# Layer 0 recurrence with products in 64x128 and 128x64 tiles, and the sample output taken from the old state

**Profiler page.** One profiled execution on the slowest core, in us unless ns is written; L12 is line 12 of the kernel. 1 busy time (PEld: TensorE's weight loads), 2 busy tenths in 40 slices (PEclk: granted clock), 3 DMA queues, 4 the chain that ended last, 5 costly groups with the idle time before them and its releaser, 6 DMA issues.

```text
span 1416.3 us, 29674 instructions
## 1 busy us (share of the span) xinstructions
PE 1085.0 (77%) x12793; PEld 636.0 (45%) x12793; DVE 470.9 (33%) x1233; ACT 256.9 (18%) x672; POOL 127.5 (9%) x176
## 2 busy tenths in 40 slices
PE   7999999997676766757567899989766767666574
PEld 4577899553333333323334566655323333232332
DVE  3736566452221212212123462453212212122123
ACT  3223233301101011010112341111111101111011
POOL 3000499100000000000001010100000000000000
PEclk9999999989888878888888898998988978889887
DMA  9522400799999999999999156488999999999994
GB/s 335 168 104 82 113 4 4 226 426 425 428 429 429 426 429 428 429 429 429 428 426 291 55 151 230 147 358 364 426 428 429 428 429 428 429 429 429 428 426 190
DMA packets 80908, 463.51 MB, mean 327 GB/s; under 512 B 24530, under 2 KB 43228, under 8 KB 55804
## 3 DMA queue, kind: packets, MB, share of 16 engines
q1 hardware_dynamic: 79180, 456.01, 79.4%
q0 software_dynamic: 1648, 6.33, 1.7%
HBM read 455.73 MB, written 6.59 MB: 326 GB/s over the span
## 4 chain that ended last, share of the span: by engine, by line
DMA 45%; PE 45%; DVE 6%; issue 2%; ACT 1%; SPq 1%; POOL 0%; POOLq 0%; DVEq 0%; ACTq 0%
DMA slot<-in_exp_w_up 42%; PE bank L825 8%; PE bank L1357 7%; PE bank L1349 6%; PE bank L1145 4%; PE bank L1364 4%; DMA slot<-in_exp_w_down 2%; PE bank L1214 2%; PE bank L1037 2%; PE bank L1028 1%; PE bank L869 1%; PE bank L883 1%; SPq L396 1%; PE bank L795 1%; PE bank L1018 1%
## 5 line engine op out<-in xcount | busy, mean ns | idle before, releaser
L1357 PE MATMUL bank<-slot,arena 128*32 128x256 f32 x3968 | 307.5, 437 | 220.0 <-DMA slot<-in_exp_w_up 220.0
L1357 PEld LDWEIGHTS bank<-slot,arena 128*32 128x32 f32 x3968 | 131.4, 123 | 371.9 <-issue 175.5
L1551 ACT COPY arena<-bank 32x256 f32<-32x256 f32 x252 | 91.6, 364 | 634.2 <-PE bank L1364 632.0
L1349 PE MATMUL bank<-h,arena 128*32 128x256 f32 x1536 | 141.7, 521 | 20.1 <-DVE arena L1921 20.1
L1925 DVE STREAM_TRANSPOSE arena<-bank 128x256 f32<-128x256 f32 x64 | 28.8, 450 | 339.9 <-PE bank L1349 339.9
L1364 PE MATMUL bank<-slot,arena 128*32 128x256 f32 x1984 | 120.4, 384 | 4.4 <-DMA slot<-in_exp_w_down 4.4
L1349 PEld LDWEIGHTS bank<-h,arena 128*32 128x32 f32 x1536 | 66.9, 151 | 89.3 <-issue 52.1
L1412 PE MATMUL bank<-arena 128*128 128x512 f32 x128 | 72.7, 655 | 33.3 <-ACT arena L1551 22.8
L631 POOL TENSOR_SCALAR arena<-arena 128x1 f32<-128x1 f32 (+2 forms) x18 | 4.6, 255 | 1023.9 <-ACT h L1528 984.2
L1364 PEld LDWEIGHTS bank<-slot,arena 128*32 128x32 f32 x1984 | 65.1, 112 | 50.7 <-issue 6.9
L2321 DVE TENSOR_TENSOR x<-bank,x 128x512 f32<-128x512 f32 x64 | 44.1, 691 | 127.2 <-PE bank L1412 126.9
(11 more groups left out here) (419 smaller groups left out, 1251.9 us busy)
## 6 DMA issues: line engine op xcount, KB each, us to landing
slot<-in_exp_w_up SPq DMA_DIRECT2D x124, 2048.0 KB, 21.5
slot<-in_exp_w_down SPq DMA_DIRECT2D x62, 2048.0 KB, 17.0
slot<-in_w_out SPq DMA_DIRECT2D x4, 2048.0 KB, 8.7
arena<-in_exp_w_up SPq DMA_DIRECT2D x4, 2048.0 KB, 23.5
slot<-in_w_in SPq DMA_DIRECT2D x3, 2048.0 KB, 9.7
slot<-in_w_in SPq DMA_DIRECT2D x4, 1536.0 KB, 7.3
slot<-in_w_in SPq DMA_DIRECT2D x5, 1024.0 KB, 7.5
slot<-in_cache_mem_k SPq DMA_DIRECT2D x4, 1024.0 KB, 12.2
```

The costliest lines, as they stand in the source:

```text
L1349: last = pe.matmul(ps[0][strip * CAP:(strip + 1) * CAP, 0:DW], G[:, t, :], h[:, t, strip * DW:(strip + 1) * DW], start=(t == 0), stop=(t = ...
L1357: last = pe.matmul(ps[bank][strip * CAP:(strip + 1) * CAP, 0:2 * FW], xs[par][:, k, :], up_cols(wup[slot_j], k, strip), start=(k == 0), st ...
L1551: last = act.copy(Y4[CAP * j:CAP * (j + 1), DW * u:DW * (u + 1)], ps[6 + j % 2][CAP * u:CAP * (u + 1), 0:DW])
```

**Timings so far.**

- time, median of 3 runs: 1413.52 us (1411.23 to 1414.32)
- span of the profiled execution: 1416.3 us
- PE / DVE / ACT / POOL busy: 77% / 33% / 18% / 9%
- DMA: 463.5 MB, mean 327 GB/s
- chain that ended last, by engine: DMA 45%, PE 45%, DVE 6%

**Task.**

```python
def rwkv7_mix(h, shift_prev, S0, ...):
    ...
    def step(S, inp):
        r_t, k_t, v_t, kk_t, b_t, d_t = inp
        sa = jnp.einsum('bhij,bhj->bhi', S, -kk_t)
        S = S * d_t[:, :, None, :] + sa[..., None] * b_t[:, :, None, :] + v_t[..., None] * k_t[:, :, None, :]
        return S, jnp.einsum('bhij,bhj->bhi', S, r_t)

    S_fin, y = lax.scan(step, S0.astype(f32), tuple(seq_major(t) for t in (r4, k4, v4, kk, kk * a4, d4)))
    ...
# per layer
x = x + mixed @ P['w_out'][i]
x = x + hier_moe(rms_norm(x, P['norm_ffn_g'][i]), ...)
```

**Modification.**

- The products of rate and keys with the decayed keys and with the receptance (NT, MT, PT, QT) become two rounds, G0 and G1: rate and key of a head stand side by side as a 64-row, 128-column weight, and 128 columns move past it. The decayed rate and key (Bn, Kn) become one round, BK, of the same kind. The output Y has a plain term and one term over 128 rows (before: three over 64), the state Z one term over 128 rows (before: two over 64). A chunk has 22 rounds.
- ScalarE lays rate and key side by side (keys_beside) and takes the gate's scale and bias over from GpSimd. VectorE evicts G0, G1 and N 384 elements wide, H3 and the start of U by half the partitions, and adds RHS.
- The sample output is worked out from the old state: both products with the old state come first, in quarters of 16 rows, and the state is updated after that, with the multiplication of the first output columns by the gate between its second and third quarter. The sync engine waits for the last update before it stores the state; the second half of w_out is loaded earlier.

```diff
-ROUNDS = {"N": "dve", "NT": "dve", "Bn": "act", "Kn": "act", "Vn": "act", "X2": "act", "X2T": "act", "MT": "dve", "U1": "dve",
-          "X4": "act", "X4T": "act", "PT": "dve", "U2": "dve", "RHS": "act", "X8T": "act", "QT": "dve", "U3": "dve",
+ROUNDS = {"N": "dve", "G0": "dve", "G1": "dve", "BK": "act", "Vn": "act", "X2": "act", "X2T": "act", "MV": "act", "U1": "dve",
+          "X4": "act", "X4T": "act", "U2": "dve", "RHS": "dve", "X8T": "act", "U3": "dve",
           "W1": "act", "S0": "act", "H1": "dve", "H2": "dve", "H3": "dve", "Z": "dve", "Y": "act"}
 
 
 def weave():
 
-    early = ["N", "NT", "Bn", "Kn", "Vn", "X2", "X2T", "MT", "U1", "X4", "X4T", "PT", "U2", "X8T", "QT", "U3", "RHS"]
-    steady = [(0, "W1"), (1, "N"), (1, "NT"), (0, "S0"), (1, "Bn"), (1, "Kn"), (0, "H1"), (1, "X2"), (1, "X2T"), (0, "H2"), (1, "Vn"), (1, "MT"),
-              (0, "H3"), (1, "U1"), (1, "X4"), (1, "X4T"), (0, "Z"), (1, "PT"), (1, "U2"), (1, "X8T"), (0, "Y"), (1, "QT"), (1, "U3"), (1, "RHS")]
-    kept = ("Bn", "Kn", "PT", "QT")
+    early = ["N", "G0", "G1", "Vn", "X2", "X2T", "BK", "X4", "X4T", "U1", "X8T", "U2", "MV", "U3", "RHS", "W1"]
+    steady = [(1, "N"), (1, "G0"), (0, "S0"), (1, "G1"), (1, "Vn"), (0, "H1"), (1, "X2"), (1, "X2T"), (0, "H2"), (1, "BK"), (1, "X4"), (1, "X4T"),
+              (1, "U1"), (0, "H3"), (1, "X8T"), (1, "U2"), (0, "Z"), (1, "MV"), (1, "U3"), (0, "Y"), (1, "RHS"), (1, "W1")]
+    kept = ("BK",)
     seq = [(0, n) for n in early]
     for c in range(NCH - 1):
         seq += [(c + d, n) for d, n in steady if not (c + d == NCH - 1 and n in kept)]
-    return seq + [(NCH - 1, n) for n in ("W1", "Bn", "S0", "Kn", "H1", "PT", "H2", "QT", "H3", "Z", "Y")]
+    return seq + [(NCH - 1, n) for n in ("S0", "BK", "H1", "H2", "H3", "Z", "Y")]
 
 
 ORDER = weave()
-LAST_FOUR = (NCH - 1, "Bn")
+LAST_FOUR = (NCH - 1, "W1")
...
-        cN, cNo, cNT, cX2, cX2T, cBn, cKn, cVn = (two(b_) for _ in range(8))
-        cUa, cUb, cQT = (two(c_) for _ in range(3))
+        cG = [[k3(b_.take(PAIRS * 2 * C), PAIRS) for _ in range(2)] for _ in range(2)]
+        cBK, cXV = ([two(b_) for _ in range(2)] for _ in range(2))
+        cX2 = two(b_)
+        cX2T = [k3(a.take(PAIRS * C), PAIRS) for a in (b_, t_)]
+        cNN = c_.take(PAIRS * 2 * C).rearrange("p (q m n) -> p q m n", q=PAIRS, m=2)
+        cUa, cUb, cMV = (k3(c_.take(PAIRS * C), PAIRS) for _ in range(3))
+        cKB = [k3(c_.take(PAIRS * 2 * C), PAIRS) for _ in range(2)]
         cZout = k3(c_.take(PAIRS * C), PAIRS)
...
-        Dt = wch[1][0:DROWS, :].rearrange("p (i j) -> p i j", i=64)
+        QUART = 16
+        Dq = [h[0:DROWS, n, :].rearrange("p (i j) -> p i j", i=QUART) for n in range(3)]
         Dv = arena[0:DROWS, 512:896].rearrange("p (v j) -> p v j", v=6)
         Dsa, Dy = arena[0:DROWS, 896:960], arena[0:DROWS, 960:1024]
+        Dscr, Dbk = arena[0:DROWS, 128:192], arena[0:DROWS, 192:194]
+        QA = arena[:, AR + 128:AR + 128 + 5 * PAIRS * T].rearrange("p (v q t) -> p v q t", v=5, q=PAIRS)
+        mg = [sb(f"mg{u}", 2 * C) for u in range(2)]
...
-                        sp.wait_ge(s["dec_sum"], 4)
-                        sp.wait_ge(s["qn_ps"], 3)
+                        sp.wait_ge(s["c_act"], c_at(NCH - 2, "Y", 1))
                     load_chunk(lambda b: [k3(b[:, 0:KT * w], KT)], [A["w_out"][l].rearrange("(k p) n -> p k n", p=128)[:, :, c0:c0 + w]])
...
+                    sp.wait_ge(s["t_act"], T_STATE_OUT + 1)
+                    for u in range(2):
+                        sp.dma_start(O["prompt_rwkv_S"][0, 0].rearrange("(q u) i j -> u i q j", u=2)[u], cZout[64 * u:64 * u + 64, :, :]).then_inc(s["rw_stored"], 16)
+
+                if l == 0:
+                    sp.wait_ge(s["dec_half"], 12)
                     for u in range(2):
                         sp.dma_start(state(O["sample_rwkv_S"])[u], wch[2][sample_rows[u], :]).then_inc(s["dec_out"], 16)
-
-                if l == 0:
                     sp.wait_ge(s["dec_out"], 32)
...
+                    link(pool.tensor_copy(mg[u][:, 0:C], dm[:, 5, :]))
+                    link(pool.tensor_copy(mg[u][side(u), C:2 * C], dm[side(u), 1, :]))
+                    link(pool.tensor_copy(mg[u][side(1 - u), C:2 * C], dm[side(1 - u), 4, :]))
                 pool.memset(cZ[0], 0.0).then_inc(s["c_zero"], 1)
...
-                for half in range(2):
-                    pieces(half, Dt, S, lambda i: row(3), ALU.mult).then_inc(s["dec_half"], 1)
-                pool.wait_ge(s["dec_half"], 2)
-                link(pieces(0, DS, S, lambda i: row(5), ALU.mult))
-                link(pieces(1, DS, S, lambda i: row(5), ALU.mult))
-                for half in range(2):
-                    pool.wait_ge(s["dec_sum"], half + 1)
-                    link(pieces(half, Dt, lambda i: row(4), lambda i: col(Dsa, i), ALU.mult))
-                    link(pieces(half, DS, S, P_, ALU.subtract))
-                    link(pieces(half, Dt, lambda i: row(1), lambda i: col(Dv[:, 2, :], i), ALU.mult))
-                    pieces(half, DS, S, P_, ALU.add).then_inc(s["dec_half"], 1)
-                    pool.wait_ge(s["dec_half"], 2 * half + 3)
-                    pieces(half, Dt, S, lambda i: row(0), ALU.mult).then_inc(s["dec_half"], 1)
-
-                pool.wait_ge(s["t_dve"], T_SCALED)
-                pool.wait_ge(s["pj_out"], 45)
-                link(pool.tensor_tensor(vld, vld, vec(V_LB), ALU.add))
-                link(pool.tensor_tensor(vld, vld, vg, ALU.mult))
-                pool.tensor_tensor(vg, vg, vec(V_LG), ALU.mult).then_inc(s["gated"], 1)
-                pool.wait_ge(s["gated"], 1)
-                pool.wait_ge(s["t_dve"], 7)
-                pool.tensor_tensor(yc[:, :, EARLY], yc[:, :, EARLY], vg[:, :, EARLY], ALU.mult).then_inc(s["e_gate"], 1)
-
-                pool.wait_ge(s["t_act"], T_STATE_OUT + 1)
-                for u in range(2):
-                    pool.dma_start(O["prompt_rwkv_S"][0, 0].rearrange("(q u) i j -> u i q j", u=2)[u], cZout[64 * u:64 * u + 64, :, :]).then_inc(s["out_stored"], 16)
+                for quarter in range(4):
+                    if quarter > 1:
+                        pool.wait_ge(s["dec_sum"], 2 * quarter - 2)
+                    pieces(quarter, part(2 * quarter), S, row(3), ALU.mult).then_inc(s["dec_half"], 1)
+                    pool.wait_ge(s["dec_half"], 2 * quarter + 1)
+                    link(pieces(quarter, S, S, row(5), ALU.mult))
+                    if quarter > 0:
+                        pool.wait_ge(s["dec_sum"], 2 * quarter - 1)
+                    pieces(quarter, part(2 * quarter + 1), S, row(0), ALU.mult).then_inc(s["dec_half"], 1)
+
+                pool.wait_ge(s["lb_in"], 1)
+                pool.tensor_tensor(vld, vld, vg, ALU.mult).then_inc(s["gated"], 1)
+                pool.wait_ge(s["dec_sum"], 8)
+                pool.wait_ge(s["dec_half"], 8)
+                for quarter in range(4):
+                    link(pieces(quarter, part(quarter), row(4), col(Dsa), ALU.mult))
+                    link(pieces(quarter, S, S, part(quarter), ALU.subtract))
+                    link(pieces(quarter, part(quarter), row(1), col(Dv[:, 2, :]), ALU.mult))
+                    pieces(quarter, S, S, part(quarter), ALU.add).then_inc(s["dec_half"], 1)
+                    pool.wait_ge(s["dec_half"], 9 + quarter)
+                    if quarter == 1:
+                        pool.wait_ge(s["lg_in"], 1)
+                        pool.wait_ge(s["t_dve"], 7)
+                        pool.tensor_tensor(yc[:, :, EARLY], yc[:, :, EARLY], vg[:, :, EARLY], ALU.mult).then_inc(s["e_gate"], 1)
 
                 pool.memset(h[:, 2, :], 0.0).then_inc(s["h_zero"], 1)
...
+                def own(b, lt, rh):
+
+                    for hf, q, u in HEADS:
+                        last[hf] = pe.matmul(ps[b + hf][side(u), C * q:C * (q + 1)], lt(u, 3 * hf + q), rh(u, 3 * hf + q), start=True, stop=True)
+
+                def by_side(b, lt, rh, qs=range(PAIRS), w=C, rows=lambda u: slice(0, 128)):
+
+                    for n, q in enumerate(qs):
+                        for u in range(2):
+                            last[u] = pe.matmul(ps[b + u][rows(u), w * n:w * (n + 1)], lt(u, q), rh(u, q), start=True, stop=True)
+
+                last = [None, None]
+
+                def rows_out(b, lt, rh, lt2, rh2):
+
+                    for hf, q, u in HEADS:
+                        pe.matmul(ps[b + hf][side(u), C * q:C * (q + 1)], lt(u, 3 * hf + q), rh(u, 3 * hf + q), start=(q == 0), stop=False, skip_group_check=True)
+                    for hf, q, u in HEADS:
+                        last[hf] = pe.matmul(ps[b + hf][side(u), C * q:C * (q + 1)], lt2(u, 3 * hf + q), rh2(u, 3 * hf + q), start=False, stop=True,
+                                             skip_group_check=True)
...
-                    for two in zip(HEADS[0::2], HEADS[1::2]):
-                        for i, term in enumerate(terms):
-                            for hf, q, u in two:
```

(169 more changed lines are left out.)

33 lines of the change are left out of this document (16 added, 17 removed).

**Forecast.** The expert stream's start, set by the landing of the sample state's store, was taken to bound the kernel: 237.5 plus 1.8, 18.7 and 8.5 gives 266.5 us instead of about 269. Forecast 1411.0 us, range 1403.5 to 1418.0.

**After the run.** Change in run time: +1.2%.

The changed kernel takes 1430.74 us (median of 4 runs, 1429.75 to 1434.76) against 1413.28 us (1411.23 to 1414.32): a ratio of 1.0117, 95% interval 1.0093 to 1.0141. It is slower, by 17.5 us. The profiled executions span 1428.7 and 1416.3 us; that of the kernel before was one of its longer ones (1418.06 us), so the spans lie closer together than the medians.

A forecast was written before the change was run, and what follows sets the result against it.

The forecast's parts named there:

- the start of the stream sets the end: Layer 0: DMA is full for the whole expert stage, so the kernel's end moves with the expert stream's start; gain 2.5 us.
- GpSimd would stand in mid-update from 237.5 us on: Sample state update: GpSimd stops until the centred columns come, at about 237.5 instead of 244.5 us, then finishes its 16 pieces.
- forecast landing of 266.5 us: Sample state's store: 237.5 us plus 1.8 for the gate, 18.7 for 16 pieces, 8.5 for the store with its landing.
- the kernel before issues the store at 257.5 us and has it landed by about 269: Sync engine before the change: stores the sample state once the recurrence is over and waits 9.6 us for it.
- the recurrence would save 13.7 us of TensorE and 7 us net: Layer 0's recurrence: 480 fewer records in four chunks at 35 a microsecond; VectorE's wider evictions and split U take part back.
- rounds with 64-row, 128-column weights overlap in pairs as the 64x64 rounds do: Recurrence on TensorE: condition for the 13.7 us, that 64x128 and 128x64 tiles overlap in pairs like 64x64 ones.
- the doubled cost that was counted: Recurrence on TensorE: a 128-column product counts double in the fall from 28 to 23 units of 24 records a chunk.
- the strongest other way: VectorE holds back the recurrence, columns no sooner, store landed at 273.5 us, about 1418 us; slower by over 0.2%: chance 0.24.

**Why the prediction was wrong.**

The forecast was 1411.0 us, 2.5 us faster, and the kernel became 17.5 us slower, far outside the range of 1403.5 to 1418.0.

**The main cause: the order in which side work stands among the recurrence's rounds made a loop of waits, and the expert stream started 13.9 us later.** The stream starts when the sample state's store has landed. Before, the store was issued at 262.97 us and had landed at 273.50; after, at 276.50 and 287.39. With VectorE's sums placed earlier and the gate's product of the early columns put behind the state's last update, and nothing else changed (both orders mended, from here on), the store was issued at 263.5 us and had landed at 274.2, and the kernel took 1418.95 us instead of 1430.74. These are 11.8 of the 17.5 us by the medians, and about 10 by the ratios to the kernel before, which ran beside each (1.0117 and 1.0046). One step of this stands by itself: with the sums already early, putting the gate's product behind the update left the recurrence's end alone (257.4 and 257.1 us), brought the store's issue from 269.25 to 263.53 us, layer 1's first product from 779.6 to 773.2 us and the time from 1424.88 to 1418.95 (ratios 1.0077 and 1.0046, with intervals that overlap a little).

The loop, from the trace: GpSimd's products with the old sample state wait for VectorE to sum them quarter by quarter (13.4 us over 4 waits), because VectorE's first sum stands late in its order, at 189.2 us. GpSimd's next work, which reads the gate, is therefore done only at 217.2 us. ScalarE may scale the gate only after that, has this scaling in its order ahead of an eviction, and stands for 9.5 us; TensorE waits for the eviction and has 83 records from 210 to 220 us, where before it had 285 to 351 in the like. VectorE's last sum, which stands behind a later round, slips with the recurrence and is done at 231.2 us; GpSimd waits 14.6 us for it and what follows from it, and its update of the state, 32 pieces, runs from 231.9 to 276.5 us, with the store behind it.

Point by point:

- **That the start of the stream sets the end**: right for the larger part. The stream is full as long as before, about 470 us, and the start's 13.9 us stand beside 17.5 us in the medians. It is not the whole: with the gate scaled late on ScalarE the stream started 9.2 us sooner and the median fell by 3 us only, as layer 1 took 648.5 us there and 642.7 in the changed kernel (profiled executions, from layer 1's first product on).
- **That GpSimd would stand in mid-update from 237.5 us on, waiting for the centred columns of the output, and that behind them come only 1.8 us of gate, 18.7 us of pieces and 8.5 us of store**: wrong, and this is the step that failed. GpSimd came to that place at 251.9 us, when the columns (250.7 us) had just been done; before that its waits for VectorE's sums had held it for 28 us in all. The forecast gave GpSimd's way to that place no time: in the profile before GpSimd was busy without a break (9.84 of 10 us), and what its pieces wait for in the new order was not gone through. Against the forecast landing of 266.5 us the store was 20.9 us late: 14.4 us are GpSimd's late arrival, 4.1 the 16 pieces (22.8 us instead of 18.7) and 2.4 the store (10.9 instead of 8.5). The stop that was forecast does exist: with the sums alone placed earlier GpSimd stood 18.6 us for the centred columns, the store was issued at 269.25 us, and the kernel took 1424.88 us.
- **That the kernel before issues the store at 257.5 us and has it landed by about 269**: misread. Five small loads stand in between, from here to the store's issue at 262.97 us and its landing at 273.50:

```profile
257.50 0.35 SPq L504 DMA_DIRECT2D gain<-in_norm_ffn_g  x1
```

  A landing at 266.5 us would thus have been 7.0 us sooner, not 2.5. And with both orders mended the state was ready at 245.6 us, but the store was issued only at 263.5, behind these loads, which start when the recurrence ends (257.1 us), and behind the store of the prompt's state.
- **That the recurrence would save 13.7 us of TensorE and 7 us net**: too high. Without the waits for side work it ended at 257.1 us, against 257.5 before, and the centred columns came at 244.4 us, against 244.5. The steady chunks are shorter, as the distance between the state's updates Z shows (VectorE's timeline; before, then with both orders mended):

```profile
192.23 1.36 DVE L2122 SCALAR_TENSOR_TENSOR gain<-gain,lam,bank 128x64 f32<-128x64 f32 x6 [1.98 <-PE bank L1145]
...
212.97 1.37 DVE L2122 SCALAR_TENSOR_TENSOR gain<-gain,lam,bank 128x64 f32<-128x64 f32 x6 [2.23 <-PE bank L1145]
...
252.21 1.37 DVE L2122 SCALAR_TENSOR_TENSOR gain<-gain,lam,bank 128x64 f32<-128x64 f32 x6 [1.78 <-PE bank L1145]
```

```profile
200.00 1.37 DVE L2233 SCALAR_TENSOR_TENSOR gain<-gain,lam,bank 128x64 f32<-128x64 f32 x6
...
218.98 1.36 DVE L2233 SCALAR_TENSOR_TENSOR gain<-gain,lam,bank 128x64 f32<-128x64 f32 x6 [0.23 <-PE bank L1150]
...
252.20 1.36 DVE L2233 SCALAR_TENSOR_TENSOR gain<-gain,lam,bank 128x64 f32<-128x64 f32 x6 [1.08 <-PE bank L1150]
```

  From first to last it is 59.98 us before and 52.20 after, 7.8 us less over three chunks, but the first comes 7.8 us later and takes it all back. In that start, with both orders mended, ScalarE lays rate and key side by side ahead of evictions (16 copies of 0.51 us in the whole recurrence), TensorE stands 2.9 us for nothing that the profile shows, and from 180 to 190 us it has 217 records at a clock of 0.72 where before it had 326 at 1.00. These three stand side by side in the trace; none was run by itself, so their shares are not known, and neither is what it costs to change the shape of the tiles between rounds.
- **That rounds with 64-row, 128-column weights overlap in pairs as the 64x64 rounds do**: wrong for the round with 64 moving columns. The timeline of TensorE in the changed kernel (L1150 are the 64x64 rounds, L1156 those with the wide weight):

```profile
170.80 0.87 PE L1150 MATMUL bank<-arena,slot 64*64 64x64 f32 x24
171.60 1.55 PE L1156 MATMUL bank<-mixedT,arena 64*128 64x64 f32 x24
173.08 1.61 PE L1150 MATMUL bank<-slot 64*64 64x64 f32 x48
```

  The round of the decayed rate and key (BK, the second line) costs 1.55 us for 24 records, as much as two rounds of 64x64 (1.61 us for 48, the third line), and two are what it replaces, so nothing was saved where 24 records a chunk, 0.7 us at 35 a microsecond, were counted. The weight loads of the same line go with it, 188 ns each for 128 columns against 135 for 64 (min/median/max in ns), though no run sets them apart from the products:

```profile
L1156 PEld LDWEIGHTS bank<-dm,arena x96: 129/135/135, 168.9 to 231.8; 64*64 64x64 f32 x96
...
L1156 PEld LDWEIGHTS bank<-mixedT,arena x96: 182/188/188, 171.6 to 250.8; 64*128 64x128 f32 x96
```

  The G rounds with 128 moving columns have 12 records in 0.87 us, 72 ns each, a little over the doubled cost that was counted. The tall tiles (128 rows, 64 columns) do pair: 24 records in 0.85 us.
- **That the strongest other way was VectorE holding the recurrence, with the columns no sooner than before, the store landed at 273.5 us and the kernel at 1418 us**: with both orders mended the numbers come close to this (columns at 244.4, landing at 274.2, 1418.95 us), but that is luck. The kernel before lands its store at 273.50 us too, so a landing there costs nothing, and the 5 to 6 us that are lost come after the expert loop. Nor were VectorE's sums the brake: with 60 of 64 terms left out of each (220 ns instead of 1220) the recurrence ended 1.1 us sooner and the kernel took 1419.26 us. Whether VectorE's wider evictions hold it back, no run tells.

**What stays open.** 5 to 6 us remain with the stream's start back in its place (ratio 1.0046, 1.0026 to 1.0067). The trace puts a like amount behind the last expert's weights: the last products with an expert's up weights start at 746.9 and 747.0 us, but layer 1's first product at 766.93 before and 773.21 with both orders mended:

```profile
766.93 8.91 PE L825 MATMUL bank<-hT,slot 128*128 128x264 f32 x32 [0.68 <-ACT hT L1538]
```

```profile
773.21 8.82 PE L840 MATMUL bank<-hT,slot 128*128 128x264 f32 x32 [0.68 <-ACT hT L1586]
```

In between, TensorE's records after the loop come behind a stop of 2.65 us for nothing that the profile shows, and the matmuls around it run at half the granted clock (3.11 us for a group that took 1.93 before; 0.50 against 1.00 from 755 to 760 us). In five kernels whose streams start at different times (the changed one, with the gate scaled late, with the sums early, with both orders mended, and with the sample's work put back as before) layer 1 begins 5.0 to 6.0 us later than the start of the stream accounts for. As the sample's work put back as before does not remove it, it goes with the new rounds or with something else that these five share. All kernels with the new rounds have such a stop, of 2.1 to 4.3 us, the kernel before has none. Putting 64, 128 or 192 empty instructions in front of TensorE's code left it at 3.3 to 3.8 us. Whether the stop brings the low clock or both have one cause, no run tells. In the two profiled executions the 6.3 us do not reach the end: the spans are 1416.3 us before and 1415.8 with both orders mended, as layer 1 took 649.4 us in the one and 642.6 in the other. That these 6.3 us are what the medians lack is thus likely, not shown. Of the 17.5 us some 10 to 12 are the start of the stream, by the run with both orders mended; in the traces it is 13.9.

**What to carry to other kernels.**

Where engines take side work in order between the rounds of a tight chain, go through each piece in the new order: what does it wait for, and which eviction stands behind it? Here a few pieces in the wrong place held three engines in turn, and a profile that shows an engine busy without a break says nothing of a new order's waits. And count a saved round at the price of its new shape: two rounds of 64x64 made into one with a weight twice as wide saved nothing here (1.55 us against 1.61).

**What the runs showed of the hardware.**

- A float32 round with 128-column weights and 64 moving columns costs twice as much a record as one of 64x64: by the starts in the timeline 62 ns (171.60 to 173.08 us for 24) against 30 (173.08 to 174.53 for 48). Its weight loads take 188 ns each, against 135 at 64 columns. The Trainium skill, "TensorE: Matmul & The Clock Gate", section "Weight-path perf modes — Fast Weight Load (FWL) and DoubleRow", says that a weight load scales with its column count and not with its bytes. The trace agrees in direction: twice the columns took 1.4 times the load's time.
- The start of U is two 64x384 additions on VectorE. The pair took 1.12 us at 186 us, while GpSimd stood idle, and 2.71 us at 206 us, while GpSimd was at its pieces. The Trainium skill, "SBUF — State Buffer", section "SBUF: two separate sides", says that a VectorE operation with two inputs in SBUF and a GpSimd operation that reads SBUF lock each other out for a whole instruction. The long pairs are in keeping with it; no run took GpSimd away to show it.
- The sample state's store, 768 KB in each of two parts, was waited for some 10 us when it was issued ahead of the expert loads, and 30.5 us behind five of them (10 MB).
- The granted clock was low in and behind stretches in which TensorE had been held: 0.77 on average over the 10 us with 83 records, in which TensorE stood 7.0 us for ScalarE, and 0.66 over those with 98, in which it stood 5.0 us for VectorE. With the gate's scale taken late it was 0.51, close to the lower of its two levels (1.2 GHz), from 250 to 260 us (112 records), behind waits of no more than 1.3 us each.
